# Hybrid decoder layer: the recurrence's chunks in two sets of buffers, and the loads of the first norm

**Trace summary.** How to read it: one execution, slowest core, us unless ns; L and a number is a source line. 1 busy time by engine, 2 the same in 40 slices (tenths; PEclk the granted TensorE clock), 3 DMA queues, 4 the chain that set the end, 5 groups by cost and what they waited for, 6 DMA issues and landing times.

```text
span 3319.5 us, 46791 instructions; the slowest of 8 cores (3261.5 to 3319.5 us)
## 1 busy us (share of the span) xinstructions
PE 2646.4 (80%) x14992; PEld 1293.2 (39%) x14992; DVE 2013.6 (61%) x4894; ACT 1205.6 (36%) x1671; POOL 339.9 (10%) x460
## 2 busy tenths in 40 slices
PE   1534787555234998889899999999999998999995
PEld 1211333222122443444445444545444443444442
DVE  2453565435999676777367789746799732333333
ACT  3552555331134222333222244422144423555454
POOL 1000000001000211000111111111111110111110
PEclk9867887797655999989999999999999998999997
DMA  9941655449712999999997576687567687656642
GB/s 166 109 52 44 132 120 111 124 135 139 92 77 102 212 210 230 246 234 231 241 250 168 188 239 205 234 219 191 168 213 220 218 217 234 203 184 209 190 158 84
DMA packets 350703, 580.80 MB, mean 175 GB/s; under 512 B 94464, under 2 KB 231296, under 8 KB 341120
## 3 DMA queue, kind: packets, MB, share of 16 engines
q0 software_dynamic: 169568, 330.07, 44.2%
q1 hardware_dynamic: 180896, 247.74, 24.6%
HBM read 544.99 MB, written 161.48 MB: 213 GB/s over the span
## 4 chain that ended last, share of the span: by engine, by line
PE 60%; DVE 15%; DMA 15%; issue 6%; ACT 4%; DVEq 1%; ACTq 0%; SPq 0%; POOL 0%; POOLq 0%
PE psall L822 22%; PE psall L835 21%; DMA ut<-u_bf 6%; DMA gates<-gstage 3%; PE psall L767 3%; DMA wq<-peer_wq 2%; PE psall L797 2%; PE psall L872 2%; PE psall L749 2%; DMA xin<-x 2%; DVE ohB L1398 2%; PE psall L777 1%; DVE att_den L1231 1%; DVE ohB L1401 1%; DVE tk_eq L1373 1%
## 5 line engine op out<-in xcount | busy, mean ns | idle before, releaser
L822 PE MATMUL psall<-uT,ut 128*128 128x512 bf16 x4096 | 969.1, 385 | 54.3 <-DMA ut<-u_bf 53.4
L835 PE MATMUL psall<-vt,act 128*128 128x512 bf16 x4096 | 950.8, 380 | 0.0
L822 PEld LDWEIGHTS psall<-uT,ut 128*128 128x128 bf16 x4096 | 395.9, 99 | 497.6 <-issue 82.3
L835 PEld LDWEIGHTS psall<-vt,act 128*128 128x128 bf16 x4096 | 392.5, 98 | 437.9 <-issue 4.1
L1425 DVE TENSOR_TENSOR yacc<-yacc,psall 128x1024 f32<-128x1024 f32 x256 | 312.1, 1219 | 299.4 <-PE psall L835 299.4
L1069 ACT CAST gstage<-psall 128x512 bf16<-128x512 f32 x512 | 292.1, 586 | 508.7 <-PE psall L797 448.9
L1092 ACT ACTIVATE hg<-psall 128x1024 bf16<-128x1024 f32 x256 | 262.2, 1024 | 500.4 <-PE psall L822 499.7
L1411 DVE TENSOR_TENSOR act<-hg,gld 128x1024 bf16<-128x1024 bf16 x256 | 176.0, 687 | 347.5 <-ACT hg L1092 343.6
L537 POOL DMA_DIRECT2D ut<-u_bf x256 | 181.8, 711 | 1732.5 <-PE psall L822 1712.0
L797 PE MATMUL psall<-ohA,ohB 128*128 128x128 bf16 x2048 | 217.4, 239 | 157.9 <-DVE ohB L1401 128.6
L797 PEld LDWEIGHTS psall<-ohA,ohB 128*128 128x128 bf16 x2048 | 164.6, 106 | 273.5 <-issue 188.7
(11 more groups left out here) (172 smaller groups left out, 2678.7 us busy)
## 6 DMA issues: line engine op xcount, KB each, us to landing
ut<-u_bf POOLq DMA_DIRECT2D x256, 512.0 KB, 6.0
vt<-v_bf POOLq DMA_DIRECT2D x48, 2048.0 KB, 11.9
gates<-gstage SPq DMA_DIRECT2D x64, 1024.0 KB, 5.3
gld<-gates SPq DMA_DIRECT2D x64, 1024.0 KB, 10.2
u_bf<-peer_ut POOLq DMA_DIRECT2D x32, 1024.0 KB, 13.2
vt<-peer_v POOLq DMA_DIRECT2D x16, 2048.0 KB, 27.7
v_bf<-vt SPq DMA_DIRECT2D x16, 2048.0 KB, 18.5
wq<-peer_wq POOLq DMA_DIRECT2D x64, 256.0 KB, 9.4
```

The lines of the kernel that those rows point to most:

```text
L822: ins = e.matmul(bank(i2), lhsT=ut[z % NUT][:, i2, k, :], rhs=uT[:, k, b * 512:(b + 1) * 512], start=(k == 0), stop=(k == 7))
L835: ins = e.matmul(bank(2 + 4 * (tt % 2) + hf), lhsT=act[u % 2][:, i, tt * 128:(tt + 1) * 128], rhs=vt[u % 2][:, i, hf * 512:(hf + 1) * 512] ...
```

**Starting point.**

| | us |
|---|---|
| median of 3 runs (lowest, highest) | 3291.66 (3282.47, 3298.60) |
| the profiled execution, its own time | 3321.04 |
| its span, slowest core (core 1) | 3319.5 |
| its other cores | 3261.5 to 3311.9 |

**Task.**

```python
z = rmsnorm(h, g_mix) @ w_in          # [x branch 512 | gate branch 512 | q | k | v]
xc = causal_depthwise_conv(x_lru, conv_w, conv_b)            # width 4
r, i = sigmoid(xc @ w_rg + b_rg), sigmoid(xc @ w_ig + b_ig)  # block-diagonal
log_a = -8 * r * softplus(-lam);  a = exp(log_a)
h = scan(a, sqrt(-expm1(2 * log_a)) * (i * xc))   # h_t = a_t h_{t-1} + b_t
y_lru = h * gelu(gate)
y = concat([rmsnorm(y_lru, g_lru_out), rmsnorm(y_att, g_attn_out)])
```

**Patch.**

- x has four buffers in the first norm instead of two; a load waits for the scaling four tiles back.
- POOL issues the two pieces of w_in for the first chunk and the gate weights, then waits until the third load into buffer 1 (tile 9) has landed, and only then issues the rest. PE waits for three groups of them apart: the first chunk's at the start, the six of chunks 1 to 3 ahead of chunk 1, the rest ahead of attention.
- `ra`, `ig` and `gt` exist twice. The convolution writes into `y32`. `gt` lies in the part of `yT` that attention writes later, and gelu is taken from PSUM directly. VectorE makes the next chunk's convolution between the square of the decay and the rest of this chunk; ScalarE copies the next chunk's x ahead of this chunk's root, and takes its gelu after it.
- The squares of finished chunks are taken beside the last chunk, into two buffers, and the root and reciprocal are replaced by exp(-0.5 ln), in two halves of the columns, each followed by its four scalings.

```diff
-    xin = [A.alloc(f"xin{j}", [128, D], F32) for j in range(2)]
+    NXI = 4
+    xin = [A.alloc(f"xin{j}", [128, D], F32) for j in range(NXI)]
...
     xl = A.alloc("xl", [128, T], F32)
-    gt = A.alloc("gt", [128, T], F32)
-    xc = A.alloc("xc", [128, T], F32)
     xcb = A.alloc("xcb", [128, T], BF16)
-    ra = A.alloc("ra", [128, T], F32)
-    ig = A.alloc("ig", [128, T], F32)
+    ra = [A.alloc(f"ra{j}", [128, T], F32) for j in range(2)]
+    ig = [A.alloc(f"ig{j}", [128, T], F32) for j in range(2)]
     tmp = A.alloc("tmp", [128, T], F32)
+    ysq = [A.alloc("ysq", [128, T], F32), xl]
+    gt = [A.alloc_at(f"gt{j}", [128, T], F32, A.offs["yT"] + 8 * T + 4 * T * j) for j in range(2)]
...
-            if i >= 2:
-                e.wait_ge(s_xs, i - 1)
-            e.dma_start(out=xin[i % 2][:], in_=x_d[i * 128:(i + 1) * 128, :]).then_inc(s_xin[i % 2], 16)
+            if i >= NXI:
+                e.wait_ge(s_xs, i - NXI + 1)
+            e.dma_start(out=xin[i % NXI][:], in_=x_d[i * 128:(i + 1) * 128, :]).then_inc(s_xin[i % NXI], 16)
...
-        for q in range(16):
+        def load_w_in(q, landed):
             col = chunk_cols[q]
-            e.dma_start(out=wsl[q][:], in_=w_in_src[:, :, col:col + 128]).then_inc(s_wsl, 16)
+            e.dma_start(out=wsl[q][:], in_=w_in_src[:, :, col:col + 128]).then_inc(landed, 16)
...
+        load_w_in(0, s_w0)
+        load_w_in(1, s_w0)
+        e.dma_start(out=wrg[:], in_=wrg_d).then_inc(s_wgl, 16)
+        e.dma_start(out=wig[:], in_=wig_d).then_inc(s_wgl, 16)
+        e.wait_ge(s_xin[1], 48)
+        for q in range(2, 8):
+            load_w_in(q, s_wl)
+        for q in range(8, 16):
+            load_w_in(q, s_wsl)
         e.dma_start(out=wv[:], in_=w_in_src[:, :, 2048:2560]).then_inc(s_wsl, 16)
         phase_end(e, 1)
-        e.dma_start(out=wrg[:], in_=wrg_d).then_inc(s_wgl, 16)
-        e.dma_start(out=wig[:], in_=wig_d).then_inc(s_wgl, 16)
         cast_tables(0, 12)
...
-                e.wait_ge(s_gsq, 4 * g + c + 1)
-                if c == 0:
-                    e.wait_ge(before_sem, before)
-                for tq in range(4):
-                    ins = e.matmul(bank(tq), lhsT=ones_f[:], rhs=sq[:, tq * 512:(tq + 1) * 512],
-                                   start=(c == 0), stop=(c == 3))
-                ins.then_inc(s_gss, 1)
...
-        e.wait_ge(s_wgl, 32)
-        for c in range(4):
-            for half in range(2):
-                q = 2 * c + half
-                e.wait_ge(s_wsl, 16 * 17)
...
             e.wait_ge(s_xcb, c + 1)
...
+        def lru_sums(c):
+            e.wait_ge(s_gsq, c + 1)
+            if c == 0:
+                e.wait_ge(s_ones, 2)
+                e.wait_ge(s_lev, 60)
+            for tq in range(4):
+                ins = e.matmul(bank(tq), lhsT=ones_f[:], rhs=ysq[c % 2][:, tq * 512:(tq + 1) * 512],
+                               start=(c == 0), stop=(c == 3))
+            ins.then_inc(s_gss, 1)
...
+        e.wait_ge(s_w0, 32)
+        e.wait_ge(s_wgl, 32)
+        for c in range(4):
+            if c == 1:
+                e.wait_ge(s_wl, 16 * 6)
+            for half in range(2):
+                for tq in range(4):
+                    in_chunk(c, half, tq)
+            lru_gates(c)
+        for c in range(4):
+            lru_sums(c)
...
+        e.wait_ge(s_wsl, 16 * 9)
...
-        def group_squares(g, y, sq, rstd):
-            for c in range(4):
-                if c > 0:
-                    e.wait_ge(s_gss, 4 * g + c)
-                e.activation(out=sq[:], in_=y[:, c, :], func=AF.Square).then_inc(s_gsq, 1)
-            e.wait_ge(s_gss, 4 * g + 4)
-            for tq in range(4):
-                e.activation(out=rstd[:, tq * 512:(tq + 1) * 512], in_=bank(tq), func=AF.Sqrt,
-                             scale=1.0 / 512, bias=EPS).then_inc(s_gsd, 1)
...
+                e.wait_ge(s_xin[i % NXI], 16 * (i // NXI + 1))
...
-        for c in range(4):
-            if c > 0:
-                e.wait_ge(s_ylru, c)
-            for half, dst in enumerate((xl, gt)):
-                for tq in range(4):
-                    u = 16 * c + 4 * half + tq
-                    e.wait_ge(s_lps, u + 1)
-                    e.copy(out=dst[:, tq * 512:(tq + 1) * 512], in_=bank(u % 8)).then_inc(s_lev, 1)
...
+        def x_copy(c):
+            e.wait_ge(s_conv, c)
+            for tq in range(4):
+                u = 16 * c + tq
+                e.wait_ge(s_lps, u + 1)
+                e.copy(out=xl[:, tq * 512:(tq + 1) * 512], in_=bank(u % 8)).then_inc(s_lev, 1)
...
+        def gate_gelu(c):
+            if c >= 2:
+                e.wait_ge(s_ylru, c - 1)
+            for tq in range(4):
+                u = 16 * c + 4 + tq
+                e.wait_ge(s_lps, u + 1)
+                e.activation(out=gt[c % 2][:, tq * 512:(tq + 1) * 512], in_=bank(u % 8),
+                             func=AF.Gelu_apprx_tanh).then_inc(s_lev, 1)
...
+        def conv_copy(c):
             e.wait_ge(s_conv, c + 1)
-            e.copy(out=xcb[:], in_=xc[:]).then_inc(s_xcb, 1)
+            e.copy(out=xcb[:], in_=y32[:, c, :]).then_inc(s_xcb, 1)
...
                     e.wait_ge(s_lps, u + 1)
-                    e.activation(out=dst[:, tq * 512:(tq + 1) * 512], in_=bank(u % 8), func=AF.Sigmoid,
+                    e.activation(out=dst[c % 2][:, tq * 512:(tq + 1) * 512], in_=bank(u % 8), func=AF.Sigmoid,
...
+        def decay(c):
             e.wait_ge(s_nsp, 3)
             e.wait_ge(s_lev, 16 * c + 16)
-            e.activation(out=ra[:], in_=ra[:], func=AF.Exp, scale=nsp[:, c:c + 1]).then_inc(s_a, 1)
+            e.activation(out=ra[c % 2][:], in_=ra[c % 2][:], func=AF.Exp, scale=nsp[:, c:c + 1]).then_inc(s_a, 1)
+
+        def beta(c):
             e.wait_ge(s_a2, c + 1)
             e.activation(out=tmp[:], in_=tmp[:], func=AF.Sqrt, scale=-1.0, bias=1.0).then_inc(s_beta, 1)
-            e.activation(out=gt[:], in_=gt[:], func=AF.Gelu_apprx_tanh).then_inc(s_gelu, 1)
-        e.wait_ge(s_ylru, 4)
-        group_squares(0, y32, tmp, ra)
...
+        def out_squares(c):
+            e.wait_ge(s_ylru, c + 1)
+            e.wait_ge(s_conv, 4)
+            if c >= 2:
+                e.wait_ge(s_gss, c - 1)
+            e.activation(out=ysq[c % 2][:], in_=y32[:, c, :], func=AF.Square).then_inc(s_gsq, 1)
...
+        x_copy(0)
+        gate_gelu(0)
+        conv_copy(0)
+        for c in range(3):
+            sigmoids(c)
+            decay(c)
+            x_copy(c + 1)
+            beta(c)
+            gate_gelu(c + 1)
+            conv_copy(c + 1)
+        sigmoids(3)
+        decay(3)
+        out_squares(0)
+        beta(3)
+        for c in (1, 2, 3):
+            out_squares(c)
+
+        e.wait_ge(s_gss, 4)
+        for h in range(2):
+            cols = slice(h * 1024, (h + 1) * 1024)
+            e.activation(out=ra[0][:, cols], in_=psall[:, cols], func=AF.Ln, scale=1.0 / 512, bias=EPS).then_inc(s_gln, 1)
+            e.wait_ge(s_gln, h + 1)
+            e.activation(out=ra[0][:, cols], in_=ra[0][:, cols], func=AF.Exp, scale=-0.5).then_inc(s_gsd, 1)
...
-        def group_norm(g, gcol0, ybase, y, rstd):
-            e.wait_ge(s_gsd, 4 * g + 4)
-            dv.step(e.reciprocal(out=rstd[:], in_=rstd[:]))
-            dv.settle(e)
-            for c in range(4):
-                e.scalar_tensor_tensor(out=yT[:, ybase + c, :], in0=y[:, c, :],
-                                       scalar=cv[:, gcol0 + c:gcol0 + c + 1], in1=rstd[:],
-                                       op0=ALU.mult, op1=ALU.mult)
...
+        def conv(c):
+            xc = y32[:, c, :]
             e.wait_ge(s_lev, 16 * c + 4)
-            dv.step(e.tensor_scalar(out=xc[:], in0=xl[:], scalar1=cv[:, c * 4 + 3:c * 4 + 4],
+            dv.step(e.tensor_scalar(out=xc, in0=xl[:], scalar1=cv[:, c * 4 + 3:c * 4 + 4],
...
+        conv(0)
+        for c in range(4):
+            a, gi = ra[c % 2], ig[c % 2]
             e.wait_ge(s_a, c + 1)
-            e.tensor_tensor(out=tmp[:], in0=ra[:], in1=ra[:], op=ALU.mult).then_inc(s_a2, 1)
+            e.wait_ge(s_ylru, c)
+            e.tensor_tensor(out=tmp[:], in0=a[:], in1=a[:], op=ALU.mult).then_inc(s_a2, 1)
+            if c < 3:
+                conv(c + 1)
             e.wait_ge(s_conv, c + 1)
-            dv.step(e.tensor_tensor(out=ig[:], in0=ig[:], in1=xc[:], op=ALU.mult))
+            dv.step(e.tensor_tensor(out=gi[:], in0=gi[:], in1=y32[:, c, :], op=ALU.mult))
             e.wait_ge(s_beta, c + 1)
             dv.settle(e)
-            dv.step(e.tensor_tensor(out=ig[:], in0=ig[:], in1=tmp[:], op=ALU.mult))
+            dv.step(e.tensor_tensor(out=gi[:], in0=gi[:], in1=tmp[:], op=ALU.mult))
             dv.settle(e)
-            dv.step(e.tensor_tensor_scan(out=tmp[:], data0=ra[:], data1=ig[:], initial=0.0,
+            dv.step(e.tensor_tensor_scan(out=tmp[:], data0=a[:], data1=gi[:], initial=0.0,
                                          op0=ALU.mult, op1=ALU.add))
-            e.wait_ge(s_gelu, c + 1)
```

(78 more changed lines are left out.)

3 lines of the change are left out of this document (removed).

**Effect.** Change in run time: -2.8%.

| | before | after |
|---|---|---|
| median of the runs, us | 3290.39 | 3201.99 |
| ratio, 95% interval | | 0.9724, 0.9686 to 0.9762 |
| profiled execution, its own time | 3321.04 | 3197.25 |

The change makes the kernel faster by 2.76% (2.4 to 3.1), 91 us of 3290 (78 to 103). The forecast was 109 gained and 3183 us; the result lies 19 us above it and inside the range.

A forecast was written before the change was run, and what follows sets the result against it. DMA fills the first norm; in the recurrence no engine bounds, they take turns. Gains of 33.4 + 45.0 + 35.6 − 5 = 109 us off 3291.7 give 3183 us, range 3162 to 3212.

The forecast's parts named there:

- First norm: Stage before the recurrence: four x buffers and late w_in loads let PE start at 62.5, 33.4 us gained.
- The rival of POOL held in its issues: First norm: POOL's last w_in issue waits to 79, its mark too; 17 us less gained, 3200 us; chance 0.13.
- The chunks: Recurrence: reordered engines give a period of 23.4 us instead of 38.4; three periods, 45.0 us gained.
- The rival of the low clock: Chunks: TensorE stays at 1.2 GHz, period 31.1 instead of 23.4, 23 us lost, 3206 us; chance 0.12.
- The tail: Last decay to end of recurrence: 34.6 us instead of 70.2, 35.6 us gained, ±3.
- Attention: Stage after the recurrence: first loads queue beside unfinished table casts; 5 us lost, between 0 and 15.
- the 204: Casts beside the recurrence: the time in us at which the twelve casts end, from about 90 + 114.

The follow-up runs named there:

- a1: The change with POOL's first barrier mark given ahead of its late loads of w_in instead of behind them; ratio to the kernel before 0.9634.
- c2: The change with its marks where they were, but without POOL's wait for tile 9, so all of w_in is issued from the start; 3193 and 3201 us.
- b2: a2 with two buffers of x instead of four, the late loads of w_in kept; ratio to the kernel before 0.9791.
- c3: a2 without the wait for tile 9 and with POOL's first mark ahead of its very first load; ratio to the kernel before 0.9667.
- d1: c3 with the first ten loads (eight chunks of w_in, two gate loads) on one semaphore instead of three; ratio to the kernel before 0.9649.
- b3: a2 with the tail's four square roots and one reciprocal back in place of logarithm and exponential by halves; 3192 us.
- a2: a1 with POOL's second barrier mark also moved, ahead of the twelve table casts; ratio to the kernel before 0.9631.
- b4: a2 with no table cast in attention's first three pairs, the last eight casts between attention and the expert stage; 3175 and 3186 us.
- b1: a2 without POOL's wait for tile 9, the first mark staying behind the gate loads; 3173 and 3184 us.
- a4: The change with the first norm of the kernel before (two buffers of x, all w_in at the start); ratio to the kernel before 0.9768.

**Why the prediction was right, and where it was not.**

**First norm: the step that failed.** Its text was "So PE starts at 62.5: **33.4 us gained**", and its whole account of POOL's issues was "POOL's 15 late issues, 0.9 us each, 13.5 us from 31, done at 45, before the stage ends". The issues were done at 46.40, as said, and ScalarE's norm at 59.9. But I took POOL to be through with them once they were issued, while its mark waits until they have landed. So PE started at 81.8, and the term was 16.5. Some 5 of these are the gate weights, loaded ahead: before, PE started 5.5 us behind ScalarE's last copy (92.8), now 0.4 us behind the mark (81.4). a1 shows the cause: with the marks alone moved, PE starts at 60.4. Behind the barrier the late loads then work against their purpose (c2), and the pace of x needed only the buffers (b2, c3).

**The rival of POOL held in its issues** named the right victim, POOL's mark, and nearly the right price (PE at 79, 3200 us), but not its mechanism: no issue stood in the change, and the mark would have come as late with no limit on loads in flight. I read 38.55 us as a limit by number; d1 shows that what comes back depends on how the loads are counted. That its 3200 us is nearly the measured 3202, and that the range, drawn to take this rival in, holds the result, is in part luck.

**The chunks** came out at 23.4 us a period, 45.2 gained beside 45.0, in the order of engines that I had worked out. The rival of the low clock did not bite: the 64 products took 14.23 us, and PE is busy 34.67 us of 46. The Trainium skill ("TensorE: Matmul & The Clock Gate", A second HAM failure mode: psum-queue depth-cycling) speaks of a clock that goes back and forth with small idles and of throughput lost by it. The trace agrees that the clock does so here (0.50, then 0.98), and shows no such loss in a period that PE does not set.

**The tail** gained 34.7 beside 35.6. The part of root and reciprocal is 10.6 of them (b3).

**Attention** was to lose 5 and lost nothing that shows. My premise was a start at 199 with casts in flight until 204. It started at 217, because the norm was late, and by then they had landed (195.4). But the 204 was wrong as well: I had w_in landed at 90, and `wv` landed at 80.6, so the casts behind it were through sooner. a2 starts attention at 196.4, when its casts have just landed (197.0 on average, 193.8 to 200.1), and takes 313.4, no more than others. So no run carries a backlog of the 5 us that I charged. That casts cost attention is true (b4, 12.7 us beside a2), but by those that stand in its pairs, as they did before.

**The sum.** 109 - 16.9 (norm) + 8.3 (attention) + 0.5 - 0.9 + 0.2 = 100.2 up to the end of attention. Half of what the norm fell short by was made up by attention, whose term had its premise wrong: two errors of opposite sign, and luck. By the medians 88 to 91 were gained. The 10 between are not explained; they are no more than what single executions differ by (the profiled one of before is 30 us above its median, and the stages behind the output stage take 2537 to 2553 us in the fourteen kernels, with the same instructions).

**What to carry to other kernels.**

A barrier whose mark is a drain on POOL's queue waits for the landing of POOL's loads (SP's drain did not wait for SP's): give the mark ahead of loads that nobody behind the barrier needs, and let their users wait on the loads' own counts. When transfers are moved later, ask of each barrier behind them when the last one lands, not when it is issued. With more buffers, the order of competing loads may no longer matter, as here; try each alone.

**What the runs showed of the hardware.**

- POOL's drain, issued behind loads of its own queue, took 19 to 57 us and ended 0.1 to 0.8 us after the last of them had landed (73.31 and 73.44 before, 81.69 and 82.44 after, 75.38 and 76.12 in c2). Behind the four first loads alone it took 15.8 us in b1 (2.92 to 18.69), and POOL's next issue came at 19.24. SP's drain took 0.10 us behind its own loads of x, with the last tile still 7 us from landing (45.69 and 52.95 after).
- POOL's queue stopped at the sixteenth piece of w_in in before, c2, c3 and d1, and went on when all loads counted on the earliest semaphore had landed: after 2.9 and 3.5 us where that were two, 34.2 where ten, 38.6 where fifteen; in a4, with two, after 0 to 1.9. The rule in these words rests on five kernels and one kind of load.
- The releaser in a row can be a messenger: 24.00 us of PE's idle time stand under a mark that SP gave on leaving the barrier, and only SP's own waits name POOL.
